# Blocks of 128 neighbouring features, and later modulation pieces, in a two-layer attention and MoE kernel

### Which function is being tuned?

```python
for l in range(2):
    mod = silu(c) @ ada_w[l] + ada_b[l]                    # 6 * 1024 numbers, ada_w[l] is 1024 x 6144
    sh1, sc1, g1, sh2, sc2, g2 = split(mod, 6)
    u = x * (1 + sc1) + sh1
    y = token_mixing(u, w_in[l], ...)                      # projections, three attentions, gates, w_out
    x = layer_norm(ALPHA * x + (1 + g1) * y, ...)
    u = x * (1 + sc2) + sh2
    y = moe_ffn(u, w_router[l], ..., w_gate[l], w_up[l], w_down[l], ws_gate[l], ...)
    x = layer_norm(ALPHA * x + (1 + g2) * y, ...)
```

### What was edited?

Block k of uT becomes the 128 neighbouring features from 128k on. The transposes of x and of the shared experts' h take contiguous columns, and w_in, the router and the shared experts' weights are loaded with matching rows. A half piece of modulation columns now fills four columns of all 128 partitions, where it filled eight columns of 64 partitions. The routed experts keep the old order of features: the copies that make u_half read PSUM with a stride of eight elements, and the product that makes h_tok reads with a stride of two and writes in two runs, so that its transposes are contiguous. The branch all_tokens gets its own uT by transposes of u_half. The modulation pieces and their loads move to later units, and the first four pieces have a PSUM bank each.

```diff
-    NEXT_AT = ({2: 3, 3: 3, 4: 2}, {5: 3, 6: 3, 7: 2}, {13: 3, 14: 3, 16: 2}, {18: 2, 21: 2, 23: 2, 24: 2})
-    OWN_AT = ({29: 3, 30: 3, 31: 2}, {32: 3, 33: 3, 34: 2}, {35: 3, 36: 3, 37: 2}, {38: 3, 39: 3, 40: 2},
-              {41: 3, 42: 3, 43: 2}, {44: 4, 45: 4}, {46: 4, 47: 4}, {48: 4, 49: 4})
-    LENT_AT = ((0, 1, 3, 6), (9, 18, 26, 33, 36, 39, 42, 45, 47), (-1, -1, -1, 33, 36, 39, 42, 45, 47))
+    NEXT_AT = ({13: 3, 14: 3, 16: 2}, {18: 2, 21: 2, 23: 2, 24: 2}, {29: 4, 30: 4}, {31: 4, 32: 4})
+    OWN_AT = tuple({u: 4, u + 1: 4} for u in range(33, 49, 2))
+    LENT_AT = ((4, 8, 12, 18), (25, 31, 33, 35, 37, 39, 41, 43, 45), (6, 10, 14, 35, 37, 39, 41, 43, 45))
...
+        def tok_rows(t):
+
+            return pb[:, UTOK_BANK[t]:UTOK_BANK[t] + 2, :].rearrange("p b n -> p (b n)").rearrange("p (c k) -> p k c", k=KD)
+
+        def mod_bank(a):
+
+            return 4 + a if a < 4 else MOD_BANK
...
-                                 w_in[l, :, c0:c0 + w].rearrange("(p k) c -> p k c", k=KD)).then_inc(s, 16)
+                                 w_in[l, :, c0:c0 + w].rearrange("(k p) c -> p k c", k=KD)).then_inc(s, 16)
...
-                    ins = nc.tensor.transpose(pb[:, k // 2, o:o + P], xs[:, t, k::KD], ident[:])
+                    ins = nc.tensor.transpose(pb[:, k // 2, o:o + P], xs[:, t, k * P:(k + 1) * P], ident[:])
...
-                if a and (j // 2 in (2, 5) or ada_order[a - 1][1] // 2 in (2, 5)):
+                if a >= 4:
                     pe.wait_ge(mod_read, a)
...
-                    h = 64 * (j % 2)
-                    for k in range(KD):
-                        ins = mm(pb[h:h + 64, MOD_BANK, q * KD + k:q * KD + k + 1], acc[:, a % 2, k::KD], ones[:, 0:1],
+                    for b in range(KD // 2):
+                        k = KD // 2 * (j % 2) + b
+                        ins = mm(pb[:, mod_bank(a), q * KD + k:q * KD + k + 1], acc[:, a % 2, b * P:(b + 1) * P], ones[:, 0:1],
                                  start=True, stop=True)
...
-                        nc.tensor.transpose(pb[:, 3, k * P:(k + 1) * P], h_tok[:, k::KF], ident[:])
+                        nc.tensor.transpose(pb[:, 3, k * P:(k + 1) * P], h_tok[:, k * P:(k + 1) * P], ident[:])
...
-                    cp(u_half[:, t, 0].rearrange("p k c -> p (k c)"), pb[:, UTOK_BANK[t]:UTOK_BANK[t] + 2, :].rearrange("p b n -> p (b n)"))\
+                    cp(u_half[:, t, 0], tok_rows(t))\
                         .then_inc(utok_hi[l], 1)
...
-                    v.tensor_tensor(h_tok, sig, pb[:, 2, F:2 * F], ALU.mult).then_inc(h_tok_ready[l], 1)
+                    v.tensor_tensor(h_tok.rearrange("p (k c) -> p c k", k=KF), sig.rearrange("p (c k) -> p c k", k=KF),
+                                    pb[:, 2, F:2 * F].rearrange("p (c k) -> p c k", k=KF), ALU.mult).then_inc(h_tok_ready[l], 1)
```

More of the change, by code:

```diff
@@ L323, in build @@
             "all_gu", "all_exp", "all_h", "all_down", "all_yacc", "all_chain"))
+        a_ident, a_turned, a_uT = (per_layer(n) for n in ("all_ident", "all_turned", "all_uT"))
         utok_done, utok_ready = per_layer("utok_done"), per_layer("utok_ready")
@@ L455, in load_item @@
                     for w, c0, c1 in ((w_router, 0, E), (ws_gate, E, E + F), (ws_up, E + F, SHW)):
-                        sp.dma_start(to[:, :, c0:c1], w[l].rearrange("(p k) c -> p k c", k=KD)).then_inc(s, 16)
+                        sp.dma_start(to[:, :, c0:c1], w[l].rearrange("(k p) c -> p k c", k=KD)).then_inc(s, 16)
                 elif kind == "sh_d":
-                    sp.dma_start(dst, ws_down[l].rearrange("(p k) c -> p (k c)", k=KF)).then_inc(s, 16)
+                    sp.dma_start(dst.rearrange("p (k c) -> p k c", k=KF), ws_down[l].rearrange("(k p) c -> p k c", k=KF)).then_inc(s, 16)
                 elif kind == "expert":
@@ L867, in shared_down @@
                     for k in range(KF):
-                        ins = nc.tensor.transpose(pb[:, SHARED_T_BANK, k * S + t * P:k * S + (t + 1) * P], h[:, t, k::KF], ident[:])
+                        ins = nc.tensor.transpose(pb[:, SHARED_T_BANK, k * S + t * P:k * S + (t + 1) * P], h[:, t, k * P:(k + 1) * P], ident[:])
                 ins.then_inc(sh_turned, 1)
@@ L882, in all_tokens @@
                 pe.wait_ge(utok_ready[l], NT)
+                pe.wait_ge(a_ident[l], 1)
+                for t in range(NT):
+                    for k in range(KD):
+                        o = (k % 2) * S + t * P
+                        ins = contract(pb[:, k // 2, o:o + P], lambda n: u_half[:, t, n, k, :], lambda n: unchoose[:, 0, 0:P], 2)
+                ins.then_inc(a_turned[l], 1)
+                pe.wait_ge(a_uT[l], 1)
                 def four(i, last=False):
@@ L1126, in all_tokens @@
             def all_tokens(l):
+                act.wait_ge(a_turned[l], 1)
+                for k in range(KD // 2):
+                    ins = cp(uT[:, 2 * k:2 * k + 2, :].rearrange("p k n -> p (k n)"), pb[:, k, :])
+                ins.then_inc(a_uT[l], 1)
                 with act.Fori(0, E // 4) as i:
@@ L1254, in mod_evacuate @@
                     q = (0, 1, None, 2, 3)[piece]
-                    h = slice(64 * half, 64 * half + 64)
-                    v.scalar_tensor_tensor(modT[h, l, q, :], pb[h, MOD_BANK, q * KD:(q + 1) * KD], float(q % 2),
-                                           adaT_bias[h, l, q, :], ALU.add, ALU.add).then_inc(mod_read, 1)
+                    k = slice(KD // 2 * half, KD // 2 * (half + 1))
+                    v.scalar_tensor_tensor(modT[:, l, q, k], pb[:, mod_bank(ada_order.index((l, j))), q * KD + k.start:q * KD + k.stop], float(q % 2),
+                                           adaT_bias[:, l, q, k], ALU.add, ALU.add).then_inc(mod_read, 1)
             def modulation_part(l, j, chunks):
@@ L1566, in u_low @@
                 dve.wait_ge(utok_hi[l], t + 1)
-                v.tensor_tensor(u_half[:, t, 1].rearrange("p k c -> p (k c)"),
-                                pb[:, UTOK_BANK[t]:UTOK_BANK[t] + 2, :].rearrange("p b n -> p (b n)"),
-                                u_half[:, t, 0].bitcast(F32).rearrange("p k c -> p (k c)"), ALU.subtract).then_inc(utok_ready[l], 1)
+                v.tensor_tensor(u_half[:, t, 1], tok_rows(t), u_half[:, t, 0].bitcast(F32), ALU.subtract).then_inc(utok_ready[l], 1)
             def crowding(l):
@@ L1588, in all_tokens @@
                 dve.wait_ge(utok_ready[l], NT)
+                v.tensor_copy(unchoose[:, 0, 0:P], ident[:]).then_inc(a_ident[l], 1)
                 dve.wait_ge(sh_down, l + 1)
+                dve.wait_ge(a_turned[l], 1)
                 for t, half in PARTS:
@@ L1764 @@
     c = constants(g["x"].shape[1])
-    ada_b = g["ada_b"].reshape(L, 6, 128, KD)
+    ada_b = g["ada_b"].reshape(L, 6, KD, 128)
     ln_gb = _np.stack([_np.stack([g["ln1_g"], g["ln1_b"]], 1), _np.stack([g["ln2_g"], g["ln2_b"]], 1)], 1)
@@ L1768 @@
         "x": g["x"][0], "cT": g["c"].reshape(128, KD), "ada_w": g["ada_w"],
-        "adaT_b": _np.ascontiguousarray(ada_b[:, (0, 1, 3, 4)].transpose(2, 0, 1, 3)), "ada_b": g["ada_b"],
+        "adaT_b": _np.ascontiguousarray(ada_b[:, (0, 1, 3, 4)].transpose(3, 0, 1, 2)), "ada_b": g["ada_b"],
         "w_in": g["w_in"], "ik_gb": _np.stack([g["ik_norm_g"], g["ik_norm_b"]], 1),
@@ L1776 @@
         "ident_c": c["ident"], "perm_c": c["perm"], "rope_c": c["rope"], "ropei_tok_c": c["ropei_tok"], "mask_c": c["masks"],
-        "lnT_c": _np.ascontiguousarray(ln_gb.reshape(L, 2, 2, 128, KD).transpose(3, 0, 1, 2, 4)),
+        "lnT_c": _np.ascontiguousarray(ln_gb.reshape(L, 2, 2, KD, 128).transpose(4, 0, 1, 2, 3)),
         "before_c": c["before"], "slot_c": c["slots"],
```

### What did one profiled run look like?

The page is one execution under the profiler, slowest core; times in us unless marked ns, Lnnn a source line. Parts: engine busy times, 40 slices in busy tenths (PEclk is TensorE's granted clock), DMA queues, the critical chain, the costliest instruction groups (busy, mean ns, idle before and its releaser), DMA issues.

```text
span 1778.4 us, 22492 instructions
## 1 busy us (share of the span) xinstructions
PE 1673.6 (94%) x8392; PEld 1009.8 (57%) x8392; DVE 745.6 (42%) x1935; ACT 398.1 (22%) x959; POOL 106.0 (6%) x171
## 2 busy tenths in 40 slices
PE   4899999998999999999978999999899999999994
PEld 3666888754444444444456668885644444444442
DVE  5555554443333333333344435553433333333335
ACT  1254421011111111111124552200111111111110
POOL 0112110020000000000001221000200000000001
PEclk9899999999999999999988999999999999999997
DMA  9844456557999999999646334772899999999990
GB/s 362 302 165 166 146 210 247 189 229 285 421 422 423 422 422 422 422 422 422 289 172 228 139 113 148 251 270 89 367 409 422 422 422 422 422 422 422 423 392 24
DMA packets 127571, 549.64 MB, mean 309 GB/s; under 512 B 7569, under 2 KB 14353, under 8 KB 78097
## 3 DMA queue, kind: packets, MB, share of 16 engines
q1 hardware_dynamic: 102464, 499.14, 69.7%
q10 hardware_dynamic: 24464, 47.52, 7.5%
q0 software_dynamic: 576, 2.10, 0.3%
HBM read 547.69 MB, written 1.05 MB: 309 GB/s over the span
## 4 chain that ended last, share of the span: by engine, by line
PE 90%; DVE 4%; DMA 2%; ACT 2%; issue 1%; POOL 0%; ACTq 0%; SPq 0%; DVEq 0%; POOLq 0%
PE pb L594 38%; PE pb L935 25%; PE pb L971 13%; PE pb L958 6%; PE pb L610 1%; DMA ring<-in_ada_w 1%; PE pb L732 1%; DMA ring<-in_w_in 1%; PE pb L743 1%; PE pb L946 1%; PE pb L948 1%; PE pb L759 1%; ACT uT L1049 1%; DVE acc L1280 1%; PE pb L639 1%
## 5 line engine op out<-in xcount | busy, mean ns | idle before, releaser
L935 PE MATMUL pb<-experts,ring 128*64 128x512 f32 x2016 | 450.4, 592 | 1.8 <-DVE ring L1637 1.8
L594 PE MATMUL pb<-uT,ring 128*128 128x256 f32 x1408 | 327.6, 387 | 11.5 <-DMA ring<-in_w_in 11.5
L935 PEld LDWEIGHTS pb<-experts,ring 128*64 128x64 f32 x2016 | 147.6, 137 | 283.4 <-issue 283.4
L594 PEld LDWEIGHTS pb<-uT,ring 128*128 128x128 f32 x1408 | 270.1, 194 | 54.4 <-DMA ring<-in_w_in 11.9
L971 PE MATMUL pb<-experts,ring 128*64 128x512 f32 x1008 | 233.8, 598 | 0.9 <-ACT ring L1034 0.9
L1646 DVE TENSOR_TENSOR ring<-ring,pb 128x256 f32<-128x256 f32 x64 | 27.0, 421 | 373.0 <-ACT ring L1151 373.0
L1663 DVE SCALAR_TENSOR_TENSOR y_half<-pb,gate_of,y_half 128x512 fp32r<-128x512 f32 x128 | 96.0, 750 | 185.1 <-ACT y_half L1161 185.1
L594 PEld LDWEIGHTS pb<-choose,u_half 128*128 128x128 f32 x1024 | 128.1, 193 | 55.2 <-issue 55.2
L1161 ACT ACTIVATE y_half<-pb,gate_of 128x512 fp32r<-128x512 f32 x128 | 88.0, 688 | 277.6 <-PE pb L971 277.6
L594 PE MATMUL pb<-choose,u_half 128*128 128x256 f32 x1024 | 141.2, 292 | 5.0 <-issue 4.9
L971 PEld LDWEIGHTS pb<-experts,ring 128*64 128x64 f32 x1008 | 67.7, 136 | 128.8 <-issue 127.4
(11 more groups left out here) (164 smaller groups left out, 1374.1 us busy)
## 6 DMA issues: line engine op xcount, KB each, us to landing
experts<-in_w_gate SPq DMA_DIRECT2D x62, 2048.0 KB, 11.2
experts<-in_w_up SPq DMA_DIRECT2D x62, 2048.0 KB, 15.7
experts<-in_w_down SPq DMA_DIRECT2D x62, 2048.0 KB, 13.3
ring<-in_w_in SPq DMA_DIRECT2D x26, 2048.0 KB, 8.7
experts<-in_ada_w ACTq DMA_DIRECT2D x20, 2048.0 KB, 9.5
ring<-in_ada_w SPq DMA_DIRECT2D x8, 1024.0 KB, 13.0
ring<-in_w_br_b SPq DMA_DIRECT2D x4, 1024.0 KB, 7.6
ring<-in_w_br_c SPq DMA_DIRECT2D x4, 1024.0 KB, 11.7
```

Source lines behind the costliest of these rows:

```text
L594: ins = mm(dst, lhs(k), rhs(k), start=(k == 0), stop=(k == n - 1))
L935: ins = mm(pb[64 * e:64 * e + 64, 2, :], xg[:, k % HALF_K, o:o + CAP], expert(l, slot, e, last)[:, 0:2, k * F:(k + 1) * F], start=(k == 0) ...
```

### How fast was the old version?

| | |
|---|---|
| median of 3 runs | 1777.5 us (1777.14 to 1778.14) |
| the profiled execution | 1780.23 us, span 1778.4 us |
| TensorE matmuls busy | 1673.6 us, 94% |
| VectorE busy | 745.6 us, 42% |
| ScalarE busy | 398.1 us, 22% |
| DMA, whole span | 309 GB/s |
| DMA, experts of layer 0 (450 to 860 us) | 422 GB/s |
| mean granted clock | 0.979 |

### Faster or slower?

Faster: a run takes 2.6% less time than it did.

| | before | after |
|---|---|---|
| median | 1777.8 us (1777.14 to 1782.64, 4 runs) | 1733.3 us (1732.51 to 1733.72, 4 runs) |
| ratio | | 0.9741, 95% interval 0.973 to 0.9753 |
| span of the profiled execution | 1778.4 us | 1731.7 us |
| TensorE matmuls busy | 1673.6 us | 1646.9 us |

The account below looks back on a forecast made before the run. TensorE was taken as the bound in the mixing stage and routed experts; terms of -11.8, -13, -13, -3, -1 and +2 us summed to about -40 us, giving 1738 us, range 1726 to 1754 us.

Parts of the forecast that it names:

- Layer 0's wait: Near layer 0's start, TensorE's 8.7 us wait and 6.71 us matmuls go with the first piece not before unit 13: -11.8 us.
- Layer 1's wait: At layer 1's projection, nearly all of TensorE's 11.5 us wait and slow matmuls go with modulation loads moved later: -13 us.
- The column pieces: Modulation pieces fall from 16 instructions, 2.08 us, to 8, 1.0 us; twelve in busy stretches and one ending the startup: -13 us.
- The transposes: Transposes read contiguous weights: -3 us for the three sites of x together, -1 us for those of the experts.
- Against it: Denser VectorE and DMA in gate units, expected to fit, and strided accesses in u_half and h_tok: +2 us.
- strongest way to a slower kernel: If h_tok's product took 1.8 us, 64 expert pairs each wait 0.8 us, 50 us in all: about 1788 us; slower 0.04.

### Why was the prediction right?

The prediction was 1738 us, by a sum of -40 us; the kernel took 1733.3 us, 44.5 us less than before. The main cause is the later modulation: with the old unit lists (NEXT_AT, OWN_AT, LENT_AT) put back into the changed kernel it took 1754.2 us, so the schedule gives 20.9 us. The new lists alone in the kernel before gave 17.9 us. Contiguous weight loads in the column pieces give 16.8 us: with every fourth column loaded in place of neighbours the kernel took 1750.1 us. The place of the code behind the branch gives 7 to 8 us: the old kernel with its code merely shifted took 1770.7 and 1771.5 us beside 1778.8 us. These add to about 45 us.

The sign and the size held, but several terms did not. Two gave about 7 us less than forecast, and the column pieces and a stop that was not in the sum gave 11 us more; so it is in part luck that the sum came within 5 us.

- **Layer 0's wait, forecast -11.8 us: right in size, half wrong in cause.** The prediction laid TensorE's wait of 8.7 us for an early modulation piece, and the slow matmuls behind it, to the piece's weights and its sums together. The whole old schedule cost 20.9 us and the early loads alone 8.9 us, without a wait in layer 0, which leaves 12.0 us for the early sums. With three loads as early as before and the sums late the wait did not return, so early loads alone do not make it. VectorE works its list in order, and six sums (4.4 us) stood ahead of the indexer keys, behind a rotation that TensorE's unit 5 releases; TensorE wanted the whole piece after unit 6.
- **Layer 1's wait, forecast -13 us: oversized.** The prediction said that nearly all of the wait of 11.5 us for the projection's weights, and of the low clock behind it, would go once three modulation loads no longer competed. Moving those loads gave 8.9 us (1742.2 us with them early again), and the traces give 9.2 us. The step "nearly all of it goes" failed. The projection's load starts only when the normalisation has released its place in the ring, and landed 10.94 us later even without the three rivals (19.68 us with them). TensorE still waited 3.3 us, and the 16 matmuls behind took 6.6 us in place of 3.6 us, at a granted clock of 0.55.
- **The column pieces, forecast -13 us: undersized, with a wrong reason.** The prediction priced a piece by its instructions, 8 full-wide ones in place of 16. A piece fell from 2.08 to about 1.0 us as forecast, and 12 of them are 12 us; the piece that ends the startup gave nothing, as start to unit 6 took 59.65 us against 59.48 us. Undoing the contiguous loads cost 16.8 us, as the clock also fell behind slow pieces in three places of layer 0, at 1.7 us each; in the trace before, the matmuls behind three such pieces took 7.3 us for 5.6 us at a mean granted clock of 0.83 to 0.84, while TensorE counted as 100% busy. The price by instructions is refuted: eight full-wide ones with a stride took 2.03 us, and 16 half-wide contiguous ones 0.6 us (the kernel 1729.2 us). At full width the stride is the cost: 128 strided columns took 0.24 us, 128 contiguous ones 0.12 us. At half width 64 strided columns took 0.13 us and 64 contiguous ones 0.04 us, but the latter also alternated between the two halves of the partitions. The Trainium skill, SBUF — State Buffer, section Door 1, has the read side of this: SBUF is read in lines of 16 bytes, and float32 accesses that each fall on a new line pay a penalty. A stride of 16 bytes (2.03 us a piece) was as slow as one of 32 bytes (2.08 us), so the measurements agree.
- **The transposes, forecast -4 us: about -1 us.** The prediction expected a gain from contiguous weights here too. Eight transposes of x took 1.04 us with a stride of 32 bytes and 1.04 us contiguous at the full clock, though the median weight load in them fell from 193 to 141 ns: it was not what spaced them. One group of layer 1 fell from 1.84 to 1.09 us, but with the granted clock at 0.56 before and 1.00 after. The experts' stretch fell by 0.6 us per layer. The step failed that carried the cost of strided loads over from the column pieces to the transposes.
- **Against it, forecast +2 us: 0.7 us seen.** The copies that make u_half took 1.02 us on ScalarE and 1.22 us on VectorE before and after, though they now read PSUM with a stride of eight. The product that writes h_tok grew from 0.42 to 0.62 us, inside the 0.6 us that it had to spare, but for the last two pairs of each layer, where TensorE waited 1.57 us in place of 1.39 us. This product was the prediction's strongest way to a slower kernel, and needed 1.8 us. The denser VectorE made no new wait of TensorE.
- **Left out of the sum: the stop in the first gather of layer 0, -7.4 us.** TensorE stopped for 4.9 us after 7 of 32 instructions, shortly behind the branch to the experts, with DMA at 1.01 of its share, and the matmuls behind it ran at a granted clock of 0.53. Shifting the code without changing the executed work removed it twice, once by code in a branch that is not taken and once by 64 waits at the start. By the Trainium skill, Runtime: NRT & Kernel Launch, section Instruction fetch mechanics, instructions come in blocks by a DMA queue of the sequencer's own, and a taken branch whose target is not yet there has to wait for one. The trace agrees in part: one transfer of an instruction queue lies inside the stop, at 417 us, but seven instructions behind the branch had run by then, and the changed kernel has such a transfer at 390 us, inside its first gather, and no stop. So a late instruction block is likely and not shown, and that the weight loads around it slowed it was not tried by itself.

### What carries over to other kernels?

Before moving background work, find for each engine what stands ahead of it in its list and the unit at which another engine wants the result: here sums cost 12 us in one layer and loads 9 us in the other, for the same modulation. Feed TensorE's weight loads contiguous columns where the moving side is a single column (2.03 against 0.95 to 1.05 us); with 128 moving columns, as in the transposes, it gave almost nothing. Look at the lengths and the clock of the matmuls behind a slow stretch, since a TensorE that counts as busy hides them. An "issue" stop shortly behind a branch can go or come with any edit of the code, so test it by shifting the code before crediting an edit with it.

### What was not expected of the hardware?

- 16 weight loads of 64 contiguous float32 columns for single-column matmuls took 0.58 to 0.63 us, and 8 of 128 took 0.95 to 1.05 us, for the same 512 columns (each loaded twice, as a float32 matmul of the code is two instructions). Half width, with the output in alternating halves of the partitions, was faster, not slower.
- Reading every fourth float32 (16 bytes, 128 columns a load) was as slow as reading every eighth (32 bytes, 64 columns a load): 2.03 us against 2.08 us per piece of 512 columns.
- 64 added waits on an idle TensorE made the kernel 7.3 us faster, as the shift of the code took away a stop of 4.9 us and the low clock behind it.
- VectorE's product over 128x256 took 0.62 us with neighbouring results written 128 elements apart, and 0.42 us contiguous, while copies of 128x1024 out of PSUM took the same 1.02 and 1.22 us with a stride of eight elements as without.
